# Hybrid diffusion block: another order of work on VectorE in the decay stage and on GpSimd in the W stage of gated DeltaNet

## Chip, cores and metric

The kernel runs on one core of a Trainium2 chip. The metric is the device time of one launch in microseconds (us).

## What is computed

Two layers of a diffusion backbone over 512 latent tokens and 256 context tokens of width 1024. Each layer mixes the tokens with three groups of heads (gated DeltaNet or GDN, latent attention, HGRN2) and then runs a squared-ReLU MLP. The change lies in GDN alone, which is run forward (d = 0) and backward (d = 1) over the tokens. The reference, cut to that part (per head, chunks of c tokens):

```python
gcum = cumsum(log_a)                                  # within a chunk
decay = exp(where(incl, gcum[:, None] - gcum[None, :], -inf))
kb = k * beta[:, None]
lower = where(strict, (kb @ k.T) * decay, 0.0)
t_inv = inverse(eye + lower)
u = t_inv @ (v * beta[:, None])
w = t_inv @ (kb * exp(gcum)[:, None])
k_end = k * exp(g_last - gcum)[:, None]
q_att = (q @ k.T) * decay
q_dec = q * exp(gcum)[:, None]
def step(s, ...):                                     # one chunk after the other
    v_new = u - w @ s
    o = q_dec @ s + q_att @ v_new
    return s * exp(g_last) + k_end.T @ v_new, o
```

In the second layer the context tokens need no output, so their q_att and q_dec are left out there.

## The kernel before

It is written by hand, one instruction stream for each engine, with semaphores between them. An engine works its stream in the order in which it is written. There are six chunks (NC) of 128 tokens, of which chunks 0 and 1 are context, and four heads (H) that are worked on side by side; chunks_out(l) is all six in layer 0 and chunks 2 to 5 in layer 1. A [128, 4 x 128] tile of one chunk takes one bank of PSUM. Fp32 matmuls are issued in two parts each, so the four heads of one product show as 8 matmuls in the trace.

GDN runs for each layer l and direction d through these stages:

- **Decay stage.** For each chunk ci TensorE writes three banks, 3 * (ci % 2) and the two after it: the sums of log decays (L658), k k^T (L660) and, where output is wanted, k q^T (L662). It waits for p1_done of chunk ci - 2 first, as that chunk used the same banks. In layer 0 TensorE also does a piece of another job in each step, ada_point (L567, L574: the modulation of the layers, whose weights SyncE loads at L379). GpSimd writes masks plus decays (mask_and, L434, two ops per chunk). VectorE's exponents(ci) (L1474, L1476) combines these with the first bank; ScalarE takes the exponential (L1168, L1170); VectorE's matrices(ci) (four products at L1484 and one at L1487) makes N_ and att and increments p1_done. VectorE's order is exponents of two chunks, then matrices of the same two.
- **Inversion.** When all six are done, transposes (L669) and merges of blocks (L679, L686, L691) give the inverse in TT.
- **W stage.** GpSimd makes kbg(ci) = k beta exp(g) in one of two buffers (L454); TensorE writes the log decays once more (L702) and W = kbg x TT (L705); ScalarE takes the exponential of the first into T_ (L1183) and copies the second, negated, into N_ (L1184); GpSimd multiplies T_ by the queries (L446, decayed_queries). From chunk 2 on kbg waits for TensorE to be through with chunk ci - 2. At present GpSimd's order is kbg(ci), then decayed_queries(ci - 1).
- **Recurrence.** TensorE waits for all decayed queries, and for GpSimd's vb (L462) and kend (L469), and then goes over the chunks one by one (L720 to L738), with ScalarE and VectorE in the loop.

Of the kernel before, what the change touches and what calls it, by code (L numbers as in the profile page):

```python
# [17 lines left out]
NC = TOK // 128  # L18
# [45 lines left out]
def number(table, layer, what, i=0):  # L64

    return layer * len(table) + table.index((what, i))
# [12 lines left out]
def trunk_program(nc, x, ctx, c, c_ctx, w_ada, b_ada, norm_mix_pre, norm_mix_post, norm_mlp_pre, norm_mlp_post,  # L79
# [6 lines left out]
    with stack:  # L86
# [150 lines left out]
        def chunks_out(l):  # L237
            return [ci for ci in range(NC) if ci * 128 >= lo_of(l)]
# [22 lines left out]
        def outs_upto(l, ci):  # L261

            return len([c for c in chunks_out(l) if c <= ci])
# [13 lines left out]
        def o_count(l, d, n):  # L277

            full = 2 * NC * l
            outs = [ci in chunks_out(l) for ci in order(d)]  # L280
            return full + d * len(chunks_out(l)) + sum(outs[:n + 1])
# [122 lines left out]
        @block.gpsimd  # L404
        def _(pool):
            count = [0]

            def link(ins):
                count[0] += 1
                ins.then_inc(pool_step, 1)  # L410
                pool.wait_ge(pool_step, count[0])

            pool.wait_ge(rows_clear, 1)
            load_rows(pool, 1, rows1_in)
            for l in range(DEPTH):

                if l:
                    pool.wait_ge(la_ready, l)
                pool.dma_start(alog[:, :], gdn_a_log[l].rearrange("d h -> (d h)").partition_broadcast(128)).then_inc(vec_in, 16)
                pool.dma_start(dtb[:, :], gdn_dt_bias[l].rearrange("d h -> (d h)").partition_broadcast(128)).then_inc(vec_in, 16)  # L420

                pool.wait_ge(gs_ready, l + 1)
                for d in range(2):
                    base = NC * (2 * l + d)
                    for ci in range(NC):
                        if ci >= 2:
                            pool.wait_ge(p1_exp_in, base + ci - 1)
                        elif ci == 0 and d == 0:
                            pool.wait_ge(gemm_evac, number(UNITS, l, "vtr", NC - 1) + 1)
                            pool.wait_ge(l2_done, 8 * (l + 1))  # L430
                        elif ci == 0:
                            pool.wait_ge(o_out, o_count(l, 0, NC - 1))
                        def mask_and(out, mask, col):
                            return nc.gpsimd.tensor_tensor(out, mask.unsqueeze(1).to_broadcast([128, H, 128]),  # L434
                                                           col.unsqueeze(2).to_broadcast([128, H, 128]), ALU.add)
                        last = mask_and(T_[:, 2 + ci % 2], madd[1 - d], g_[:, ci, d, :])
                        if ci in chunks_out(l):
                            last = mask_and(TT[:, 2 + ci % 2], madd[d], ng[:, ci, d, :])
                        last.then_inc(gmask_ready, 1)
                    pool.wait_ge(p1_done, base + NC)  # L440
                    for ci in range(NC):
                        nc.gpsimd.tensor_copy(TT[:, ci], ident.unsqueeze(1).to_broadcast([128, H, 128])).then_inc(eye_ready, 1)
                    def decayed_queries(ci):

                        pool.wait_ge(eg_exp, o_count(l, d, -1) + outs_upto(l, ci))
                        nc.gpsimd.tensor_tensor(T_[:, ci], T_[:, ci], qT[:, :, 128 * ci:128 * ci + 128], ALU.mult).then_inc(qd_ready, 1)  # L446
                    pool.wait_ge(gemm_evac, number(UNITS, l, "vtr", NC - 1) + 1)
                    pool.wait_ge(tt_evac, NTT * (2 * l + d) + NTT)
                    if d == 1:
                        pool.wait_ge(u_out, (NC - 1) * (2 * l + 1))  # L450
                    for ci in range(NC):
                        if ci >= 2:
                            pool.wait_ge(w_out_s, base + ci - 1)
                        nc.gpsimd.tensor_tensor(kbg[ci % 2], ktok[:, ci], bg[:, ci, d, :].unsqueeze(2).to_broadcast([128, H, 128]),  # L454
                                                ALU.mult).then_inc(kbg_ready, 1)
                        if ci - 1 in chunks_out(l):
                            decayed_queries(ci - 1)
                    decayed_queries(NC - 1)
                    for n, ci in enumerate(order(d)):
                        if n >= 2:  # L460
                            pool.wait_ge(v_out, base + n - 1)
                        nc.gpsimd.tensor_tensor(vb[n % 2], vtok[:, ci], beta[:, ci, d, :].unsqueeze(2).to_broadcast([128, H, 128]),  # L462
                                                ALU.mult).then_inc(vb_ready, 1)
                        if n < NC - 1:
                            if n < 2:
                                pool.wait_ge(w_out_s, base + NC - 1 + n)
                            else:
                                pool.wait_ge(u_out, (NC - 1) * (2 * l + d) + n - 1)
                            nc.gpsimd.tensor_tensor(kend[n % 2], ktok[:, ci], kd[:, ci, d, :].unsqueeze(2).to_broadcast([128, H, 128]),  # L469
                                                    ALU.mult).then_inc(kend_ready, 1)  # L470

                pool.wait_ge(ho_evac, o_count(l, 1, NC - 1))
                pool.dma_start(R[64:96, 7, 2 * TOK:2 * TOK + 2 * SEQ], k_rope).then_inc(rope_in, 16)

                pool.wait_ge(rope_done, 5 * l + 1)
                for h in range(H):
                    ins = nc.gpsimd.tensor_copy(KH[64:96, h, :], KR[64:96, :])
                ins.then_inc(kr_copied, 1)

                lo = lo_of(l)  # L480
                pool.wait_ge(kr_copied, l + 1)
                pool.wait_ge(rope_done, 5 * (l + 1))
                pool.wait_ge(y_ready, 6 * (l + 1))
                for b in (0, 1, 2, 3, 6, 7):
                    link(nc.gpsimd.tensor_copy(y_high[b][:, lo:], Y[:, b, lo:]))
                    nc.gpsimd.tensor_tensor(Y_r[:, b, lo:], Y[:, b, lo:], y_high[b][:, lo:], ALU.subtract).then_inc(y_parts_early, 1)
                    if b == 0:
                        pool.wait_ge(out_high_ready, 4 * l + 1)
                        at = slot(l, "out", 0)
                        nc.gpsimd.tensor_tensor(ring_r[:, at, :], ring[:, at, :], out_w_high[0], ALU.subtract).then_inc(y_parts_early, 1)  # L490
# [830 lines left out]
        def _(dve):  # L1321
# [67 lines left out]
            for l in range(DEPTH):  # L1389
# [77 lines left out]
                for d in range(2):  # L1467
                    base = NC * (2 * l + d)

                    def exponents(ci):  # L1470
                        dve.wait_ge(p1_out, base + ci + 1)
                        G = ps[:, 3 * (ci % 2), :].rearrange("p (h d) -> p h d", h=H)
                        dve.wait_ge(gmask_ready, base + ci + 1)
                        last = v.tensor_tensor(T_[:, ci % 2], T_[:, 2 + ci % 2], G, ALU.subtract)  # L1474
                        if ci in chunks_out(l):
                            last = v.tensor_tensor(TT[:, ci % 2], G, TT[:, 2 + ci % 2], ALU.add)  # L1476
                        last.then_inc(p1_exp_in, 1)

                    def matrices(ci):

                        dve.wait_ge(p1_exp, base + ci + 1)
                        KK, QK = 3 * (ci % 2) + 1, 3 * (ci % 2) + 2
                        for h in range(H):
                            last = v.scalar_tensor_tensor(N_[:, ci, h, :], ps[:, KK, 128 * h:128 * h + 128], nbeta[:, ci, d, h:h + 1],  # L1484
                                                          T_[:, ci % 2, h, :], ALU.mult, ALU.mult)
                        if ci in chunks_out(l):
                            last = v.tensor_tensor(att[:, ci], ps[:, QK, :].rearrange("p (h d) -> p h d", h=H), TT[:, ci % 2], ALU.mult)  # L1487
                        last.then_inc(p1_done, 1)
                    for ci in range(0, NC, 2):
                        exponents(ci)  # L1490
                        exponents(ci + 1)
                        matrices(ci)
                        matrices(ci + 1)
                    bb = NB * (2 * l + d)
                    mT, mTT = (over_heads(masks[:, i, :]) for i in ((0, 7) if d == 0 else (7, 0)))
                    dve.wait_ge(eye_ready, 2 * NC * (2 * l + d) + 2 * NC)
# [261 lines left out]
```

## Time and profile before

| | us |
|---|---|
| median of 3 runs | 3168.28 |
| lowest, highest | 3162.87, 3174.23 |
| the profiled execution, device time | 3162.87 |
| its span, first to last instruction | 3161.1 |
| TensorE matmul busy | 2895.8 (92%) |
| VectorE busy | 1257.6 (40%) |
| ScalarE busy | 840.9 (27%) |
| GpSimd busy | 206.4 (7%) |
| mean granted TensorE clock | 0.962 of 2.4 GHz |

Busy shares are means over the whole span; the stages differ. GpSimd has only 7% in all, but nearly all of its work falls into the stages described above. In the rows below a time in front is the start in us from the begin of the span, the number after it is the duration; the bracket at the end gives the idle time of that engine just before, and what ended it. PE is TensorE, PEld its weight loads, DVE VectorE, ACT ScalarE, POOL GpSimd, SPq SyncE's DMA queue. The name region stands for the big buffer R in which N_, T_, TT and att lie.

### The profile page before, as it was taken

Reading aid. Unit: us, or ns where it says so; the run is one execution under the profiler, and the core shown is the slowest. Engines: PE = TensorE matmul, PEld = TensorE weight load, DVE = VectorE, ACT = ScalarE, POOL = GpSimd, SP = SyncE. Lnnn points to the kernel's source line nnn. Section 1 sums busy time; section 2 is a strip of 40 time slices with the busy share of each in tenths; the row PEclk is TensorE's granted clock in tenths of the full one; section 3 lists DMA queues with packets and bytes.
Section 4 is the critical chain, followed back from the end, with each engine's and each line's share of the span. In section 5 each row is a group of like instructions: output and inputs, shape, how many; then the busy total and the mean of one; then the engine's idle time right before and its main releaser. Section 6 shows DMA issues by size and latency. Waiting matters only on the chain. (4 is left out here: it accounts for less than half of the span.)

```text
span 3161.1 us, 35784 instructions
## 1 busy us (share of the span) xinstructions
PE 2895.8 (92%) x15708; PEld 2250.3 (71%) x15708; DVE 1257.6 (40%) x1855; ACT 840.9 (27%) x1188; POOL 206.4 (7%) x214
## 2 busy tenths in 40 slices
PE   8978989999998997999999897888899888989997
PEld 4647878656884775888888564878746665668886
DVE  2336354101772515232433333636301654354444
ACT  4161212111013534212212415111120015442222
POOL 1001312000001200000000000131200002000000
PEclk9989999999999999999999998999999999999998
DMA  6111130311331010112112010000021001122331
GB/s 213 41 40 55 54 107 18 103 40 53 107 109 43 1 54 27 60 61 67 60 61 67 27 54 27 1 1 1 1 63 44 14 6 40 54 67 94 104 96 53
DMA packets 143361, 173.09 MB, mean 55 GB/s; under 512 B 5398, under 2 KB 116760, under 8 KB 143207
## 3 DMA queue, kind: packets, MB, share of 16 engines
q1 hardware_dynamic: 142256, 170.36, 16.5%
q8 instruction: 124, 2.03, 0.3%
q0 software_dynamic: 672, 0.37, 0.1%
q14 instruction: 30, 0.25, 0.0%
q10 hardware_dynamic: 279, 0.09, 0.0%
HBM read 168.71 MB, written 2.10 MB: 54 GB/s over the span
## 5 line engine op out<-in xcount | busy, mean ns | idle before, releaser
L518 PE MATMUL ps<-modulated,weights 128*128 128x512 f32 (+3 forms) x1920 | 661.9, 507 | 17.8 <-ACT modulated L1058 10.2
L518 PEld LDWEIGHTS ps<-modulated,weights 128*128 128x128 f32 (+1 forms) x1920 | 368.6, 192 | 306.1 <-issue 278.4
L946 PE MATMUL ps<-region_r 128*128 128x512 f32 (+1 forms) x1536 | 378.8, 355 | 0.0
L946 PEld LDWEIGHTS ps<-region_r 128*128 128x128 f32 x1536 | 271.9, 188 | 45.2
L946 PE MATMUL ps<-modulated_r,region_r 128*128 128x512 f32 (+1 forms) x768 | 235.8, 362 | 21.8 <-DVE modulated_r L1690 21.7
L946 PE MATMUL ps<-mixed_r,weights_r 128*128 128x512 f32 (+1 forms) x768 | 234.5, 360 | 0.0
L946 PE MATMUL ps<-region_r,weights_r 128*128 128x512 f32 (+1 forms) x768 | 232.8, 358 | 0.0
L946 PE MATMUL ps<-mixed_r,region_r 128*128 128x512 f32 (+1 forms) x768 | 231.6, 357 | 0.0
L1348 DVE TENSOR_TENSOR weights_r<-weights,region_r 128x2048 fp32r<-128x2048 f32 x64 | 146.4, 2288 | 148.0 <-ACT region_r L1034 148.0
L686 PE MATMUL ps<-region,mixed 128*128 128x128 f32 x1728 | 194.9, 275 | 0.0
L686 PEld LDWEIGHTS ps<-region,mixed 128*128 128x128 f32 x1728 | 193.9, 192 | 0.0
L946 PEld LDWEIGHTS ps<-modulated_r,region_r 128*128 128x128 f32 x768 | 145.1, 190 | 51.5 <-issue 15.6
L1510 DVE TENSOR_TENSOR region<-ps,region 128x512 f32<-128x512 f32 x216 | 147.9, 691 | 38.9 <-PE ps L686 38.7
L946 PEld LDWEIGHTS ps<-mixed_r,region_r 128*128 128x128 f32 x768 | 146.2, 190 | 21.8
L946 PEld LDWEIGHTS ps<-mixed_r,weights_r 128*128 128x128 f32 x768 | 145.6, 190 | 21.2
L946 PEld LDWEIGHTS ps<-region_r,weights_r 128*128 128x128 f32 x768 | 144.2, 188 | 20.7
L789 PEld LDWEIGHTS ps<-region 128*128 128x128 f32 x1120 | 128.5, 191 | 34.3 <-DVE region L1570 24.4
L789 PE MATMUL ps<-region 128*128 128x128 f32 (+1 forms) x1120 | 133.6, 277 | 19.2 <-DVE region L1570 18.3
L1701 DVE TENSOR_TENSOR region_r<-region 128x768 fp32r<-128x768 f32 (+1 forms) x64 | 52.8, 826 | 220.4 <-ACT region L1300 220.4
L1300 ACT ACTIVATE region<-ps,cst 128x768 f32<-128x768 f32 (+1 forms) x64 | 50.9, 796 | 334.3 <-PE ps L946 334.3
L434 POOL TENSOR_TENSOR region<-k_f_sb,gdn_small 128x512 f32<-128x512 f32 x44 | 44.7, 1040 | 1216.1 <-ACT region L1160 1149.7
L1034 ACT ACTIVATE region_r<-weights 128x2048 fp32r<-128x2048 f32 x64 | 122.0, 1907 | 0.0
(279 smaller groups left out, 3846.2 us busy)
## 6 DMA issues: line engine op xcount, KB each, us to landing
weights<-in_w_mlp SPq DMA_DIRECT2D x64, 1024.0 KB, 5.3
weights<-in_w_ada SPq DMA_DIRECT2D x40, 1024.0 KB, 5.3
weights<-in_w_in SPq DMA_DIRECT2D x34, 1024.0 KB, 5.2
region<-in_w_ada SPq DMA_DIRECT2D x8, 1024.0 KB, 17.2
weights<-in_w_out SPq DMA_DIRECT2D x8, 1024.0 KB, 5.2
modulated<-in_x SPq DMA_DIRECT2D x2, 1024.0 KB, 9.9
out<-region SPq DMA_DIRECT2D x4, 512.0 KB, 2.6
weights<-in_w_in SPq DMA_DIRECT2D x2, 640.0 KB, 5.2
```

Of the source, the lines that this page charges most:

```text
L434: return nc.gpsimd.tensor_tensor(out, mask.unsqueeze(1).to_broadcast([128, H, 128]), col.unsqueeze(2).to_broadcast([128, H, 128]), ALU.add)
L518: last = mm(dst[0:m, CTX + a:CTX + b], w[:, k, m0:m0 + m], rhs[:, k, a:b], start=(first and k == 0), stop=(final and k == ks - 1))
L686: last = mm(ps[:, ci, 128 * h:128 * h + 128], Woff[ci][:, h, :], x[:, h, :], start=True, stop=True)
L789: last = mm(ps[:, bank, first:first + 64 * ne].rearrange("p (e n s) -> p e n s", e=ne, n=blocks_of), HK[d][:, h, 128 * ci:128 * ci + 128], ...
L946: last = mm(dst[:, CTX + a:CTX + b], w[:, k, m], r[:, a:b], start=(k == 0 and r is r_low), stop=(k == KB - 1 and w is low))
L1034: af(w_high[j % 2], ring[:, n % NSLOT, :], ACT.Copy).then_inc(w_high_ready, 1)
L1300: copied(l, what, u, af(hid[:, b, lo:], src, ACT.Relu, bias=zero_col))
L1348: v.tensor_tensor(ring_r[:, at, :], ring[:, at, :], w_high[j % 2], ALU.subtract).then_inc(w_low_ready, 1)
L1510: v.tensor_tensor((T_ if k == 3 else TT)[:, ci], o, T_[:, ci], ALU.add).then_inc(t_ready, 1)
L1701: v.tensor_tensor(hid_high[:, b, lo:], z, z, ALU.mult)
```

## The change

Two orders of instructions are changed, and no instruction is added or removed. On GpSimd, in the W stage, decayed_queries(ci) comes right behind kbg(ci), ahead of kbg(ci + 1); the three waits that stood before the loop stand in its first pass. On VectorE, in the decay stage, the order exponents 0, 1, matrices 0, 1, exponents 2, 3, matrices 2, 3 and so on becomes exponents 0, 1, matrices 0, exponents 2, matrices 1, exponents 3, matrices 2 and so on.

```diff
@@ GpSimd, W stage
-                    def decayed_queries(ci):
-
-                        pool.wait_ge(eg_exp, o_count(l, d, -1) + outs_upto(l, ci))
-                        nc.gpsimd.tensor_tensor(T_[:, ci], T_[:, ci], qT[:, :, 128 * ci:128 * ci + 128], ALU.mult).then_inc(qd_ready, 1)
-                    pool.wait_ge(gemm_evac, number(UNITS, l, "vtr", NC - 1) + 1)
-                    pool.wait_ge(tt_evac, NTT * (2 * l + d) + NTT)
-                    if d == 1:
-                        pool.wait_ge(u_out, (NC - 1) * (2 * l + 1))
                     for ci in range(NC):
+                        if ci == 0:
+                            pool.wait_ge(gemm_evac, number(UNITS, l, "vtr", NC - 1) + 1)
+                            pool.wait_ge(tt_evac, NTT * (2 * l + d) + NTT)
+                            if d == 1:
+                                pool.wait_ge(u_out, (NC - 1) * (2 * l + 1))
                         if ci >= 2:
                             pool.wait_ge(w_out_s, base + ci - 1)
                         nc.gpsimd.tensor_tensor(kbg[ci % 2], ktok[:, ci], bg[:, ci, d, :].unsqueeze(2).to_broadcast([128, H, 128]),
                                                 ALU.mult).then_inc(kbg_ready, 1)
-                        if ci - 1 in chunks_out(l):
-                            decayed_queries(ci - 1)
-                    decayed_queries(NC - 1)
+                        if ci not in chunks_out(l):
+                            continue
+                        pool.wait_ge(eg_exp, o_count(l, d, -1) + outs_upto(l, ci))
+                        nc.gpsimd.tensor_tensor(T_[:, ci], T_[:, ci], qT[:, :, 128 * ci:128 * ci + 128], ALU.mult).then_inc(qd_ready, 1)
@@ VectorE, decay stage
-                    for ci in range(0, NC, 2):
+                    for ci in range(NC):
                         exponents(ci)
-                        exponents(ci + 1)
-                        matrices(ci)
-                        matrices(ci + 1)
+                        if ci:
+                            matrices(ci - 1)
+                    matrices(NC - 1)
```

## Rows read from the trace of the kernel before

**Rows 1.** The page: the chain that ended last, shares of the span by engine.
```profile
PE 24%; DVE 3%; issue 3%; ACT 1%; POOL 0%; ACTq 0%; DVEq 0%
```

**Rows 2.** Windows: from:to, length, busy (x instructions) of PE, PEld, DVE, ACT, POOL; clock, DMA.
```profile
232.60:269.50 36.90, 25.63 (x204) 19.91 (x200) 17.52 (x42) 8.98 (x15) 11.26 (x12) 0.94 0.43 143
349.30:365.00 15.70, 12.34 (x100) 11.23 (x101) 0.00 (x0) 7.57 (x14) 13.72 (x13) 1.00 0.00 1
...
1972.20:2000.10 27.90, 18.31 (x128) 17.77 (x128) 15.12 (x38) 6.79 (x11) 10.14 (x10) 0.86 0.00 1
```

**Rows 3.** Timeline of the decay stage, layer 0, forward.
```profile
242.33 1.11 DVE L1484 SCALAR_TENSOR_TENSOR region<-ps,gdn_small,region 128x128 f32<-128x128 f32 x4
242.74 0.19 PEld L567 LDWEIGHTS ps<-weights,silu_c 128*32 128x32 f32 x8 [3.48 <-DVE region L1487]
...
246.44 0.97 PEld L574 LDWEIGHTS ps<-row_select,weights 128*128 128x128 f32 x8
...
246.75 0.69 DVE L1474 TENSOR_TENSOR region<-region,ps 128x512 f32<-128x512 f32 x1 [2.71 <-PE ps L662]
...
251.41 0.69 DVE L1474 TENSOR_TENSOR region<-region,ps 128x512 f32<-128x512 f32 x1 [3.37 <-PE ps L662]
...
254.66 0.23 PEld L567 LDWEIGHTS ps<-weights,silu_c 128*32 128x32 f32 x8 [3.48 <-DVE region L1487]
...
260.25 0.69 DVE L1474 TENSOR_TENSOR region<-region,ps 128x512 f32<-128x512 f32 x1 [4.29 <-PE ps L662]
```

**Rows 4.** Timeline of the decay stage, layer 1, forward.
```profile
1976.78 2.15 DVE L1484 SCALAR_TENSOR_TENSOR region<-ps,gdn_small,region 128x128 f32<-128x128 f32 x8
...
1977.95 1.42 PEld L658 LDWEIGHTS ps<-k_f_sb,gdn_small 128*128 128x128 f32 x8 [2.01 <-DVE region L1484]
...
1982.26 0.97 PEld L658 LDWEIGHTS ps<-k_f_sb,gdn_small 128*128 128x128 f32 x8
...
1982.57 0.69 DVE L1474 TENSOR_TENSOR region<-region,ps 128x512 f32<-128x512 f32 x1 [3.63 <-PE ps L662]
...
1985.24 0.69 DVE L1474 TENSOR_TENSOR region<-region,ps 128x512 f32<-128x512 f32 x1 [1.39 <-PE ps L662]
...
1986.45 1.12 DVE L1484 SCALAR_TENSOR_TENSOR region<-ps,gdn_small,region 128x128 f32<-128x128 f32 x4
...
1988.22 1.44 PEld L658 LDWEIGHTS ps<-k_f_sb,gdn_small 128*128 128x128 f32 x8 [3.20 <-DVE region L1487]
```

**Rows 5.** Timeline of the W stage, layer 0, forward: its first chunks, and its end.
```profile
349.48 2.04 POOL L454 TENSOR_TENSOR mixed<-region,gdn_small 128x512 f32<-128x512 f32 x2 [76.56 <-ACT region L1178]
...
350.57 1.16 PE L705 MATMUL ps<-region,mixed 128*128 128x128 f32 x8
...
351.77 0.69 ACT L1183 ACTIVATE region<-ps,cst 128x512 f32<-128x512 f32 x1 [2.43 <-PE ps L705]
...
352.53 1.27 POOL L446 TENSOR_TENSOR region<-region 128x512 f32<-128x512 f32 x1 [1.01 <-ACT region L1183]
...
353.75 1.04 POOL L454 TENSOR_TENSOR mixed<-region,gdn_small 128x512 f32<-128x512 f32 x1
...
364.71 1.04 POOL L462 TENSOR_TENSOR mixed<-region,gdn_small 128x512 f32<-128x512 f32 x1
```

**Rows 6.** Timeline of the W stage, layer 1, forward: first decayed queries, first vb.
```profile
2085.93 1.27 POOL L446 TENSOR_TENSOR region<-region 128x512 f32<-128x512 f32 x1 [1.42 <-ACT region L1183]
...
2093.65 1.04 POOL L462 TENSOR_TENSOR mixed<-region,gdn_small 128x512 f32<-128x512 f32 x1
```

**Rows 7.** Idle before TensorE's L705; SyncE's waits, 225 to 620 us; L720 at half clock.
```profile
  POOL mixed L454: 13.5, 28
...
SPq L379 <- PE ps L574: 338.0, 12, 110.2
...
542.47 2.08 PE L720 MATMUL ps<-mixed,region 128*128 128x128 f32 x8
```

## Prediction

> **What bounds the kernel now.** I read the views in this order. The page first: the span is 3161.1 us, and of what its chain that ended last names, TensorE holds 24% of the span against 3% for VectorE and none for GpSimd [rows 1]. So a change pays or costs by how long TensorE is made to wait. The diff touches two stretches of the GDN part, each run four times (two layers, two directions), so next came the windows over those stretches [rows 2]: the decay stage (the loop that fills N_ and att) and the W stage (the loop that fills N_ with the W matrices and T_ with decayed queries). In the decay stage TensorE is busy 25.6 of 36.9 us and its granted clock is 0.94 (layer 0) or 0.86 (layer 1), so there are waits and stretches at 1.2 GHz. In the W stage GpSimd is busy 13.7 of 15.7 us: its queue sets the pace there, TensorE follows. Then the timeline of each stretch, to see who releases whom.
>
> Decay stage, layer 0 [rows 3]: TensorE waits 3.48 us before chunk 2 and again before chunk 4, and not at all before chunks 3 and 5. The reader is to see why: VectorE does matrices(1) at 242.33, long before TensorE has finished chunk 2, so chunk 3 may start at once (246.44). Layer 1 has the same shape [rows 4]: chunk 3 starts at 1982.26 behind chunk 2 without a wait, chunk 4 waits 3.20 us.
>
> W stage, layer 0 [rows 5]: GpSimd makes kbg(0), kbg(1), then queries(0), then kbg(2) and so on. While it works on one, TensorE and ScalarE work on the other, and a chunk costs about the sum of GpSimd's two products. The rows also hold one full trip without overlap: kbg(0) starts at 349.48, its matmul at 350.57, ScalarE's exponential at 351.77, queries(0) at 352.53, kbg(2) at 353.75.
>
> **VectorE's order (decay stage).** Nothing is added or removed; matrices(1) and matrices(3) move behind exponents(2) and exponents(4). TensorE's chunk 3 waits for matrices(1), since it writes the same banks; exponents(2) waits for TensorE's chunk 2. So TensorE, having finished chunk 2, now waits for exponents(2) and matrices(1), and the same again between chunks 4 and 5. Queued behind the waiting VectorE instruction is nothing but that matrices call; ScalarE's exponential of chunk 1 and GpSimd's masks were let go by exponents(1), which keeps its place. The waits that exist (before chunks 2 and 4, and at the end) stay as they are.
> Price, layer 0: from the start of exponents(3) to TensorE's start on chunk 4 it is 254.66 - 251.41 = 3.25 us. Put behind exponents(2) at 246.75 this gives 250.00, where chunk 3 started at 246.44: 3.56 us later [rows 3]. Chunk 5 the same. Twice 3.56 in each of two directions: 14.2 us.
> Price, layer 1: chunk 1 is a context chunk with no att product. exponents(2) takes 1986.45 - 1985.24 = 1.21 us as exponents(3) does, four products and the release 1977.95 - 1976.78 = 1.17 us: 1982.57 + 2.38 = 1984.95 against 1982.26, 2.69 us. Chunk 5 waits for a full matrices(3): 1988.22 - 1985.24 = 2.98, and TensorE's start lay 0.31 us before that of the exponents, so 3.29 us [rows 4]. Together 5.98, twice: 12.0 us. The edit: 26.2 us.
> Could it cost nothing? Only if TensorE had something else to wait for there, and before chunk 3 the trace has no wait in any of the four.
>
> **GpSimd's order (W stage).** Again the same instructions; queries(ci) moves ahead of kbg(ci+1). It needs ScalarE's exponential of chunk ci, which comes only after TensorE's W matmul of chunk ci, which needs kbg(ci). So the trip shown above is made in full for each chunk: 1.09 + 1.20 + 0.76 + 1.22 = 4.27 us from one kbg to the next [rows 5]. Behind the waiting product stand kbg(ci+1), for which TensorE waits, and finally the first vb, for which TensorE's recurrence waits. TensorE's other matmul of the chunk (the decays, L702) is hidden beneath the trip.
> Price, layer 0: before, the first kbg to the first vb took 364.71 - 349.48 = 15.23 us; after, 6 x 4.27 = 25.6: 10.4 us. Layer 1 has queries for four chunks alone: before, from queries(2) to vb 2093.65 - 2085.93 = 7.72 us [rows 6]; after, 1.22 + 3 x 4.27 = 14.0: 6.3 us. Both directions: 33.4 us. The last queries no longer follow the last but one on GpSimd, which is already in this count.
> Moving the three waits inside the loop to ci == 0 changes nothing: same waits, same place in the queue.
> Is something ahead that takes the delay up? The weight loads don't: SyncE waits 338.0 us for TensorE's L574 in this part of the program [rows 7]. The recurrence behind starts from vb and is a chain through TensorE. I take nothing back.
>
> **The clock.** Both edits give TensorE new gaps. What a gap does: in the decay stages eight waits stand before chunks 2 and 4 (four of them in rows 3 and 4, the other direction repeats them). After one (242.74) the granted clock stays at 2.4 GHz and the chunk takes 4.01 us to the next exponents; after the seven others it goes to 1.2 GHz for a while, and the chunk takes 260.25 - 254.66 = 5.59 us, or in layer 1 4.62 instead of 2.98 [rows 3, 4]. So a fall costs about 1.6 us. The change makes eight new waits of this length; seven falls make 8 x 7/8 x 1.6 = 11.2 us. Bounds: 0, and chunks 3 to 5 wholly at 1.2 GHz, which doubles them: in layer 0 an even chunk has 4.01 and an odd one 251.41 - 246.44 = 4.97, so twice (4.97 + 4.01 + 4.97), in layer 1 twice 3 x 2.98, less the 1.6 already paid in each stage, 39 us.
> In the W stage the gap is shorter, 2.3 us in every 4.27. The nearest rows speak both ways: gaps of 2.01 us in layer 1 were followed by 1.2 GHz [rows 4], the present W stages with gaps under 1 us stay at 1.00 [rows 2]. At 1.2 GHz the eight matmuls of a chunk take 2.08 us [rows 7] in place of 1.16 [rows 5], and only those of W are on the trip; two such groups, 4.2 us, still fit into a trip of 4.27 + 0.92. So 0.92 us for each of the 16 chunks that wait. Bounds 0 and 14.7; between rows that speak both ways I take six tenths, 9 us.
> The Trainium skill, page "TensorE: Matmul & The Clock Gate" (section Terms, the entry of the throttled time), prices the lower clock at the throttled time times one half. By that rule six tenths of the 79 us of the new W stages would cost 24 us, by the rows 9; it is rival (b).
>
> **The sum.** 26.2 + 33.4 + 11.2 + 9 = 79.8 us. The profiled execution took 3162.87 us, 1.8 us outside its span, and is the fastest of the three; on it the sum gives 3242.7, on the median 3168.28 it gives 3248.1. I say 3246. That is 2.5% slower.
>
> **Rivals.**
> (a) Only the queues count, the clock hardly reacts: 59.6 us, 3223 to 3228. For it: one of eight waits had no fall, and the W stage stands at 1.00. Against it: seven of eight. Chance 0.12.
> (b) At the lower clock all of TensorE's work in the W stage is paid, the hidden matmuls too: the new W stages take twice 25.6 and twice 14.0, 79 us, and six tenths of that at half speed are 24 us in place of 9. The sum is then 94.6 us, 3258 to 3263. For it: the decays are issued right behind W and double too. Against it: the fit of 4.2 us into the trip, above. Chance 0.10.
> (c) The lower clock becomes the rule in both stretches: 59.6 + 39 + 14.7 = 113 us, 3276 to 3281. It would need that the clock doesn't come back between two gaps; in the decay stage it came back within the chunk behind the gap each time. Chance 0.14.
> (d) One of the two reorderings doesn't bite, because TensorE waits for something else in that place. If the decay stage is free: 33.4 + 9 = 42 us, 3205 to 3211; if the W stage is: 37 us, 3200 to 3206. Against it: in the W stage TensorE waited 28 times for L454 already [rows 7], and the banks force matrices(1) before chunk 3. Chance 0.05.
> (e) On the other side, not slower: the recurrence behind the W stage takes the delay up, because it waits for something with a time of its own, a weight load above all. It decides once such a wait exceeds the 17.5 us (7.1 + 10.4, layer 0, one direction) by which TensorE comes later; the time then stays near 3168. Against it: the loads wait for TensorE [rows 7]. Chance 0.03, of which 0.01 for a gain by over 0.3%.
> The forecast itself, two full reorderings with some falls, 3230 to 3257: chance 0.56.
>
> **Range.** From (a) to the lower end of (c): 3221 to 3275. It leaves out (d), (e) and most of (c), some 2 in 10. Within 0.3% (about 9.5 us, what a measurement of this kernel can tell from no change) 0.02, faster 0.01, slower 0.97.
>
> **What the profile after would show.** Decay stage: TensorE waits for VectorE's att product (in layer 1 once for its scalar product) before every chunk from 2 on, not before 2 and 4 alone; the stage in layer 0 some 7 us longer plus falls. W stage: each of the 20 decayed-query products is preceded by about 2 us of idle GpSimd released by ScalarE (some 40 us in all), TensorE's W matmuls wait about 2.3 us each for kbg, and the stage takes some 26 us in layer 0. More half-clock stretches in both. It is wrong if the chunk trip in the W stage comes out far from 4.27 us, if chunk 3 starts right behind chunk 2, or if the clock in the W stages stays at 1.00 or goes down for good.

## The result, and the profile after

The changed kernel takes 3255.0 us (median of four runs, 3250.05 to 3262.53) against 3165.57 us before (median of four): ratio 1.0281, 95% interval 1.0255 to 1.0306, 89 us slower. Run again beside the first group of experiments below, it took 3262.59 against 3157.65, 1.0323 (1.0296 to 1.0349), 105 us. The profiled execution took 3268.93 us, 14 us over its median, and the stage figures below are its own; how the 89 us between the medians divide among the stages was not profiled.

Windows over the stages of the changed kernel (from:to, length, busy time of PE, PEld, DVE, ACT and POOL, then the granted clock and the DMA share). In each half: decay, W (first kbg to first vb), recurrence; the first three lines are layer 0 forward, the last three layer 1 forward.

```profile
233.01:278.05 45.04, 27.73 (x204) 22.21 (x201) 17.52 (x42) 8.99 (x15) 11.21 (x12) 0.90 0.33 117
358.01:385.64 27.63, 16.86 (x96) 15.17 (x96) 0.00 (x0) 7.53 (x13) 13.56 (x12) 0.74 0.00 0
385.64:432.12 46.48, 42.11 (x288) 33.64 (x288) 8.64 (x22) 5.05 (x9) 11.30 (x12) 0.82 0.36 125
...
2034.25:2071.93 37.68, 22.78 (x128) 21.72 (x128) 15.13 (x38) 6.80 (x11) 10.12 (x10) 0.76 0.00 1
2151.92:2174.48 22.56, 13.51 (x80) 12.56 (x80) 0.00 (x0) 5.89 (x10) 11.07 (x11) 0.75 0.00 0
2174.48:2213.68 39.20, 31.71 (x192) 29.57 (x192) 7.26 (x20) 3.58 (x6) 11.25 (x12) 0.71 0.00 1
```

The recurrence of layer 0 forward, and the same windows of layer 1, in the kernel before:

```profile
364.71:404.38 39.67, 35.29 (x288) 28.67 (x288) 8.64 (x22) 5.05 (x9) 11.24 (x12) 1.00 0.42 147
...
2080.07:2093.65 13.58, 9.76 (x80) 9.21 (x80) 0.00 (x0) 5.90 (x10) 11.01 (x10) 1.00 0.00 0
2093.65:2128.44 34.79, 27.30 (x192) 25.36 (x192) 7.26 (x20) 3.58 (x6) 11.28 (x12) 0.85 0.00 1
```

Against [rows 2] and the lines just above, VectorE, ScalarE and GpSimd are busy for the same time as before in every stage; only the lengths and the clock have changed. Windows of all twelve stages added up give this table, in us, with the part at 1.2 GHz in brackets, which is twice (1 - clock) times the length. The inversion between decay and W takes 319.8 to 319.9 us in every kernel of this study.

| kernel, one profiled execution | decay x4 | W x4 | recurrence x4 |
|---|---|---|---|
| before | 131.8 (28) | 57.6 (0) | 150.3 (24) |
| changed | 172.2 (67) | 98.0 (44) | 170.2 (75) |
| difference | 40.4 | 40.3 | 19.9 |

That is 100.6 of the 106.0 us by which the span grew; 4.8 us of the rest lie between the two layers' GDN parts, where nothing was changed, and go with a clock that was low for longer there (99 against 85 us at 1.2 GHz).

In the recurrence the low clock can be seen to come in from the W stage. Layer 0 forward, either side of the first vb:

```profile
378.00:385.64 7.64, 4.21 (x19) 3.62 (x17) 0.00 (x0) 2.83 (x5) 3.48 (x3) 0.50 0.00 0
385.64:401.90 16.26, 14.79 (x64) 10.90 (x64) 1.38 (x2) 1.09 (x2) 6.55 (x8) 0.50 0.32 108
```

In all four passes of the changed kernel such a stretch at 1.2 GHz begins 1.0 to 7.9 us ahead of the first vb and reaches 13 to 23 us behind it. In the kernel before, layer 0 forward has none, and the other three have one that begins 0.7 to 0.9 us behind the first vb and is 3.4 or 10.2 us long.

The order that the diff made can be read in the timeline of the decay stage, layer 0 forward, chunks 2 and 3 (start, duration; idle before and its releaser):

```profile
243.12 0.19 PEld L565 LDWEIGHTS ps<-weights,silu_c 128*32 128x32 f32 x8 [3.48 <-DVE region L1485]
...
247.13 0.69 DVE L1472 TENSOR_TENSOR region<-region,ps 128x512 f32<-128x512 f32 x1 [4.34 <-PE ps L660]
...
250.10 0.97 PEld L572 LDWEIGHTS ps<-row_select,weights 128*128 128x128 f32 x8 [3.20 <-DVE region L1485]
```

and of the W stage (L451 makes kbg, L703 is the W matmul, L1181 the exponential, L456 the decayed queries):

```profile
358.01 1.04 POOL L451 TENSOR_TENSOR mixed<-region,gdn_small 128x512 f32<-128x512 f32 x1 [76.57 <-ACT region L1176]
...
360.30 0.69 ACT L1181 ACTIVATE region<-ps,cst 128x512 f32<-128x512 f32 x1 [2.43 <-PE ps L703]
...
361.07 1.26 POOL L456 TENSOR_TENSOR region<-region 128x512 f32<-128x512 f32 x1 [2.01 <-ACT region L1181]
362.29 1.04 POOL L451 TENSOR_TENSOR mixed<-region,gdn_small 128x512 f32<-128x512 f32 x1
...
366.59 1.04 POOL L451 TENSOR_TENSOR mixed<-region,gdn_small 128x512 f32<-128x512 f32 x1
367.68 2.08 PE L703 MATMUL ps<-region,mixed 128*128 128x128 f32 x8 [1.40 <-POOL mixed L451]
...
371.78 1.04 POOL L451 TENSOR_TENSOR mixed<-region,gdn_small 128x512 f32<-128x512 f32 x1
```

Where [rows 3] had chunk 3 begin at 246.44 without a wait, it now waits 3.20 us for matrices(1). Where [rows 5] had a second kbg at once, it comes 4.28 us after the first, then 4.30, then, with the W matmul at 1.2 GHz (2.08 in place of 1.16 us), 5.19.

### The profile page after: what moved, and what is told of

Its sections match the earlier page's. It is cut to its first block and busy times, and to the rows that moved or that the text cites. A ratio compares the mean times of both kernels' runs of the same rounds, so it can differ in the third digit from the quotient of the medians.

```text
span 3267.1 us, 35784 instructions
## 1 busy us (share of the span) xinstructions
PE 2953.7 (90%) x15708; PEld 2296.7 (70%) x15708; DVE 1258.3 (39%) x1855; ACT 840.7 (26%) x1188; POOL 206.7 (6%) x214
## 5 line engine op out<-in xcount | busy, mean ns | idle before, releaser
L944 PEld LDWEIGHTS ps<-mixed_r,region_r 128*128 128x128 f32 x768 | 146.0, 190 | 20.8
## 6 DMA issues: line engine op xcount, KB each, us to landing
modulated<-in_x SPq DMA_DIRECT2D x2, 1024.0 KB, 10.1
```

The costliest lines, as they stand in the source:

```text
L944: last = mm(dst[:, CTX + a:CTX + b], w[:, k, m], r[:, a:b], start=(k == 0 and r is r_low), stop=(k == KB - 1 and w is low))
```

## The experiments

They ran in three groups, each on a chip of its own and together with the kernel before. A difference in us is one between medians; the ratio is formed from all the runs of both kernels and can stand for a few us more or less, and where it does both are given. Stage figures are from each kernel's one profiled execution, in us, with the part at 1.2 GHz in brackets. How far one execution can be trusted: the W stages of the kernel before, of decay_one_by_one and of one_by_one_rows_early have the same instructions in the same order, and their recurrences took 150.3, 154.5 and 155.5 us.

**w_order_only.** The kernel before with the GpSimd part of the diff alone.

> Only GpSimd's new order in the W stage; VectorE's order in the decay stage as before. Theory A (two independent chains of waits, plus the clock): the four W stages together grow from 57.6 us by 33 us from the trip and some 7 to 9 us from the lower clock, the decay stages keep their 131.8 us, and the recurrences behind grow too, by up to the 20 us that the changed kernel shows, because they begin at the lower clock. Total 45 to 62 us over the kernel before. Theory B (the recurrence's 20 us come from the other edit, or from the two together): total 40 to 43 us, recurrences within 3 us of 150.3 us.

Measured: 3202.08 us, ratio 1.0149 (1.0123 to 1.0176), 44 us, or 47 by the ratio. Stages: decay 132.8 (31), W 94.3 (25), recurrence 160.0 (50). The recurrences grew by 10 us with this edit alone, so theory B falls; but that is half of the 20 us. The total is at the lower edge of what A expected.

**decay_order_only.** The kernel before with the VectorE part alone.

> Only VectorE's new order in the decay stage; GpSimd's order as before. Theory A: the four decay stages grow from 131.8 us by 26 us of waits and 8 to 15 us of lower clock, W stages and recurrences keep their 57.6 and 150.3 us: total 34 to 42 us over the kernel before, and with the other edit alone it adds up to the changed kernel's 89 us. Theory B (the edits hide part of each other or add to each other): the two single gains don't add up to 89 us within 8 us.

Measured: 3212.13 us, ratio 1.0171 (1.0145 to 1.0197), 54 us, more than expected. Stages: decay 174.5 (76), W 59.1 (4), recurrence 157.3 (41). The clock is worse than expected, and the recurrences, expected unchanged, took 7.0 us more, though the clock of the W stages ahead of them was 1.00 in three and 0.88 in one. In layer 0 forward TensorE was busy for 25.6 us of the decay stage before [rows 2]; with this edit the stage reads

```profile
233.49:282.40 48.91, 31.60 (x205) 24.57 (x201) 17.51 (x42) 8.99 (x15) 11.21 (x12) 0.80 0.31 108
```

The same matmuls keep TensorE busy 6 us longer. Added, the two halves give 44 + 54 = 98 us, or 47 + 54 = 101 by the ratios.

**both_again.** The changed kernel itself, beside its halves.

> The changed kernel again, beside the two halves of it on the same chip. 84 to 94 us over the kernel before. Its stages: decay 170 to 175 us, W 96 to 100 us, recurrence 160 to 172 us, of which the part at 1.2 GHz moves from execution to execution.

Measured: 105 us over before, 7 us more than the halves together and above the range I gave; by the ratios 102 against 101. Stages: decay 175.2 (74), W 98.7 (45), recurrence 168.2 (71). The edits add up as far as these runs can tell; the 7 us are within what the intervals leave open (each is some 8 us to either side). The recurrences add up too: 10 and 7 us alone, 17.9 together.

**filled_w_gaps.** The changed kernel with matmuls that nobody reads in TensorE's W stage gaps:

```diff
+                        if ci - 1 in chunks_out(l):
+                            for h in range(8):
+                                mm(ps[:, 5, 0:128], TT[:, ci, h % 4, :], TT[:, ci, h % 4, :], start=True, stop=True)
                         pe.wait_ge(kbg_ready, base + ci + 1)
```

> The changed kernel with eight matmuls of 128x128 more, into a bank that nobody reads, in each gap of TensorE in the W stage (1.78 us of work at 2.4 GHz in a gap of 2.3 us and more); the result doesn't use them. Theory A (the lower clock begins in the W stage's gaps and is carried into the recurrence): the clock is 2.4 GHz through the W stages, each of which takes the bare trips (25.6 and about 19.9 us, 91 us together against 98), and the recurrences come back to 150 to 158 us: 15 to 27 us faster than the changed kernel. Theory B (the recurrences are longer for a reason of their own, a wait or their own gaps): only the W stages gain, 5 to 9 us, and the recurrences stay at 165 to 170 us. Theory C (the extra matmuls stand in the way): W stages longer than 98 us.

Measured: 3239.07 us, ratio 1.0263 (1.0237 to 1.029), 23.5 us faster than both_again (19 by the ratios) with 128 more matmuls. Its W stage and recurrence in layer 0 forward, and the W stage of layer 1 backward:

```profile
364.03:389.71 25.68, 21.42 (x176) 20.08 (x176) 0.00 (x0) 7.54 (x13) 13.59 (x12) 1.00 0.00 1
389.71:430.73 41.02, 36.64 (x288) 29.48 (x288) 8.64 (x22) 5.05 (x9) 11.28 (x12) 0.96 0.41 142
...
2308.31:2328.23 19.92, 15.38 (x128) 14.65 (x128) 0.00 (x0) 5.89 (x10) 11.10 (x11) 1.00 0.01 1
```

At a clock of 1.00 the W stage takes 25.68 and 19.92 us, the bare trips. W together 92.7 (3) against 98.7 (45), recurrences 154.6 (34) against 168.2 (71): theory A. In all four passes the low stretch of the recurrence now begins behind the first vb, as in the kernel before. So of this clock 6.0 us were paid in the W stage itself and the larger part behind it. The decay stages, where nothing was filled, were 6.6 us shorter in this execution too (168.6 for 175.2), so some 20 us, not the whole difference between the two executions, can be put down to the fillers.

**filled_both_gaps.** The same, and eight more unread matmuls (into bank 7, `if 1 <= ci < NC - 1`) behind the matmuls of chunks 1 to 4 in the decay stage.

> The changed kernel with eight unread matmuls more in each gap of TensorE in the W stage, as in the run filled_w_gaps, and eight more in each gap before chunks 2 to 5 of the decay stage. Theory A (the decay stage's growth over the 26.2 us of waits is the lower clock, paid where TensorE comes out of a gap): the decay stages fall from some 172 us toward 131.8 + 26.2 = 158 us or below, as the falls that the kernel before has are filled too; W and recurrence as in that run (92.7 and 154.6 us): total 10 to 20 us under it. Theory B (the growth is waits that I have not counted): decay stages stay within 3 us of 168 to 175 us. In layer 1 the gap before chunk 2 is only 2.0 us and 1.78 us are put in, so little can be gained there.

Measured: ratio 1.0174 (1.0147 to 1.0202), 57 us over before. Each measured against the kernel before beside it, that is 24 us under filled_w_gaps, somewhat more than expected. Decay 152.0 (21), W 92.8 (3), recurrence 160.4 (48). The decay stages are 16.6 us under filled_w_gaps (168.6) and below 158, as theory A has it. Most of that is in layer 1, whose two stages take 30.5 us each where the changed kernel had 37.7 and 36.7. The recurrences, which were to stay at 154.6, took 5.8 us more.

The 57 us that remain are near the price of the waits alone, 59.6, but not for that reason alone: the stages grew by 20.2 (decay, which also lacks falls of the clock that the kernel before has), 35.2 (W) and 10.1 us (recurrence), 65.5 in all, and the rest of this execution, where nothing was changed, was 5.7 us shorter. With the W stages at 2.4 GHz, then, the recurrences took 154.6 in one kernel and 160.4 in the other: of the 17.9 us in both_again 8 to 14 came from the W stage's gaps, and 4 to 10 from falls of the clock behind it, which decay_order_only has too.

**decay_one_by_one.** Back to the kernel before, with the opposite order on VectorE:

```diff
-                    for ci in range(0, NC, 2):
-                        exponents(ci)
-                        exponents(ci + 1)
-                        matrices(ci)
-                        matrices(ci + 1)
+                    for ci in range(NC):
+                        exponents(ci)
+                        matrices(ci)
```

> The kernel before with VectorE's order exponents 0, matrices 0, exponents 1, matrices 1 and so on. Theory A (what counts is how early matrices(ci) comes, since TensorE's chunk ci + 2 waits for it): matrices(0) no longer waits for TensorE's chunk 1. Layer 0 is then set by TensorE's own 4.0 and 5.0 us per chunk, about 32 us per stage in place of 37 to 39, layer 1 by VectorE's round of exponents, ScalarE and matrices, 4.4 us, about 26 us in place of 27.8: decay stages 131.8 to 115-120 us, total 12 to 20 us faster than the kernel before. Theory B (any order other than pairs costs, because VectorE then waits for ScalarE in each chunk): decay stages 132 us or more, not faster.

Measured: 3167.12 us, ratio 1.0009 (0.999 to 1.0029), no gain. Layer 1's stages came out as expected (25.6 and 25.2 us); layer 0's took 39.6 and 39.2, where the kernel before has 36.9 and 39.3. Its timeline before chunk 2 says what I had overlooked:

```profile
244.28 0.57 ACT L1076 ACTIVATE weights<-ps 128x512 f32<-128x512 f32 x1
...
245.00 1.94 PE L567 MATMUL ps<-weights,silu_c 128*32 128x512 f32 x8 [3.77 <-ACT weights L1076]
```

matrices(0) had ended at 241.8 us. TensorE's even chunks also wait for ScalarE's copy of the modulation rows, which ScalarE has in its stream behind the exponential of the odd chunk before.

**queries_on_vector.** The kernel before, GpSimd's loop without the decayed queries, and VectorE with

```diff
+                    for ci in chunks_out(l):
+                        dve.wait_ge(eg_exp, o_count(l, d, -1) + outs_upto(l, ci))
+                        v.tensor_tensor(T_[:, ci], T_[:, ci], qT[:, :, 128 * ci:128 * ci + 128], ALU.mult).then_inc(qd_ready, 1)
```

> The kernel before with the decayed queries multiplied on VectorE (idle in the W stage) in place of GpSimd. Theory A (GpSimd's queue of two products per chunk sets the W stage's pace): TensorE's 1.78 us per chunk set it, TensorE starts the recurrence 1.5 to 2.5 us earlier in each of four stages: 4 to 12 us faster. Theory B (the trip is what counts before too): within 3 us of the kernel before. Its gaps before the recurrence are shorter, so fewer stretches at 1.2 GHz may follow.

Measured: 3158.97 us, ratio 0.9977 (0.9959 to 0.9996): 2 us faster, or 7 by the ratio. From the first kbg to the recurrence's first matmul the four stages take 54.2 us in place of 63.0, but the recurrences behind took 3 us more from there on.

**both_better_orders.** The two last edits together.

> The two edits of decay_one_by_one and queries_on_vector together. If they are independent the gains add up: 16 to 32 us faster than the kernel before, and 105 to 125 us faster than the changed kernel.

Measured: 3157.42 us, ratio 0.9978 (0.9956 to 1.0): 3 us, or 7 by the ratio, less than expected. Layer 0's decay stages took 38.9 and 37.6 us; the next run shows what still holds them, ScalarE's row copy.

**one_by_one_rows_early.** decay_one_by_one with ScalarE's row copy ahead of the odd chunk's exponential:

```diff
-                if p % 2 == 0 and p > first:
-                    g = ADA_FIRST + p // 2 - 1
-                    ada_rows(g, ring[:, LOADS.index((0, "ada", p - 1)) % NSLOT, :], 6)
+                if p % 2 == 1:
+                    g = ADA_FIRST + p // 2
+                    ada_rows(g, ring[:, LOADS.index((0, "ada", p)) % NSLOT, :], 6)
```

> decay_one_by_one, with ScalarE's copy of the modulation rows (L1076) moved one chunk earlier in its stream (ahead of the exponential of the odd chunk, not of the even one). Theory A (in decay_one_by_one layer 0 gained nothing because TensorE's even chunks then waited for that copy, which stands behind ScalarE's exponentials of the chunk before): layer 0's decay stages fall from 39 us to 31 to 34 us each, layer 1's stay at 25 to 26 us, decay stages together 113 to 120 us, total 8 to 20 us faster than the kernel before. Theory B (layer 0 is set by the round exponents, ScalarE, matrices, or by the clock): layer 0 stays at 37 us or more.

Measured: 3153.15 us, ratio 0.9967 (0.9945 to 0.9989). Layer 0's decay stages take 31.4 and 32.1 us, the four together 114.2 (9) in place of 131.8. The wait of decay_one_by_one is gone from the timeline:

```profile
239.80 0.68 DVE L1487 TENSOR_TENSOR region<-ps,region 128x512 f32<-128x512 f32 x1
...
240.53 0.16 PEld L567 LDWEIGHTS ps<-weights,silu_c 128*32 128x32 f32 x8 [0.83 <-DVE region L1487]
```

Of 17.6 us gained in the stage the whole kernel shows 10 by the ratio, 6 by the medians. In its execution the recurrences took 155.5 us in place of 150.3 and the W stages 59.1 in place of 57.6.

**three_moves.** That kernel and queries_on_vector together.

> one_by_one_rows_early and queries_on_vector together. If independent: decay 113 to 120 us, from the first kbg to the recurrence's first matmul 54 to 56 us in place of 63: 14 to 28 us faster than the kernel before.

Measured: 3138.65 us, ratio 0.9924 (0.9899 to 0.9949): 21 us faster than the kernel before, 24 by the ratio. Decay 114.6 us, from the first kbg to the recurrence's first matmul 54.9, both as expected.

**three_moves_filled.** Twelve unread matmuls more in the gap before the inversion and six in the gap before the recurrence.

> three_moves with 12 unread matmuls in TensorE's gap before the inversion and 6 in its gap before the recurrence. Theory A (the lower clock that follows these two gaps costs TensorE's time behind them): inversion and recurrence begin at 2.4 GHz, share at 1.2 GHz there down from some 40 us to under 20, 5 to 15 us faster than three_moves. Theory B: the inversion's first instructions wait for VectorE anyway and the recurrence falls later on its own: within 4 us of three_moves.

Measured: 3136.59 us, ratio 0.9925 (0.99 to 0.9949), no different from three_moves: theory A's clock, but theory B's time. Its four recurrences, from their first matmul, ran wholly at 2.4 GHz, 137.0 us in place of 149.2 (145.0 in the kernel before); one from layer 0 and one from layer 1:

```profile
358.53:396.94 38.41, 34.30 (x284) 28.48 (x280) 8.64 (x22) 5.38 (x9) 7.27 (x7) 1.00 0.44 152
...
2090.87:2120.94 30.07, 23.74 (x192) 22.11 (x192) 7.26 (x20) 3.58 (x6) 7.95 (x8) 1.00 0.00 1
```

The inversions took 319.8 us as everywhere. In the same execution the untouched stretch between the two layers' GDN parts took 1409 us in place of 1377, at 0.95 instead of 0.97; in the other executions of this study it took 1377 to 1395. Whether that goes with the fillers or is scatter from execution to execution, these runs don't decide.

## Why the prediction was right, and where it wasn't

The direction, the size and the waits that both orders make held: 3246 was forecast, 3255 measured, and 79.8 us against 89. One cost was left out, and that the total came so near owes something to luck: in the profiled execution, 14 us over its median, the three stages grew by 100.6 us, 20.8 more than the sum. By its steps:

- **VectorE's order, 26.2 us.** In layer 1 right: the wait is 2.61 us before chunk 3 and 3.20 before chunk 5, for 2.69 and 3.29 of delay. In layer 0 a little too high. I put the 3.25 us that pass before an even chunk in front of an odd one; an odd chunk is let go 2.97 us after its exponents (250.10 - 247.13), so it costs 3.28 and not 3.56. The 0.28 us are ScalarE's row copy, the second thing for which an even chunk waits, and the same copy later stopped decay_one_by_one. The term is 25.1 us.
- **GpSimd's order, 33.4 us.** Right: the trip is 4.28 us for 4.27, and the bare stages 25.68 and 19.92 us stand in filled_w_gaps, for 25.6 and 13.58 + 6.3. One argument for it was misread: the 28 waits for L454 in [rows 7] count each wait of TensorE twice, for its weight load and for its matmul, and are 14.
- **The clock in the decay stage, 11.2 us.** Measured 40.4 - 25.1 = 15.3 in the profile after, and 17.6 in decay_order_only (174.5 - 131.8 - 25.1). Up to the wait that ends the stage the clock falls 14 times in the profile after, for 7 before, as counted; but four of the 14 stretches at 1.2 GHz last twice as long as the others, where before none does. With the ends of the stages that is 67 to 76 us at 1.2 GHz in place of 28.
- **The clock in the W stage, 9 us.** Measured 98.0 - 91.2 = 6.8, where 91.2 is twice 25.68 + 19.92. 45% of the stage ran at the lower clock, where I had taken 60%. The price of a chunk there was right: the trip at 1.2 GHz, 366.59 to 371.78, took 5.19 us, 0.92 more than 4.27.
- **The recurrence, which I priced at nothing: the step that failed.** I asked what it could take up and not what it could lose. It took 19.9 us more (17.9 in both_again), at 75 us of 1.2 GHz in place of 24. The low clock comes in from the W stage's gaps: with these filled the recurrences took 154.6 and 160.4 us, so that 8 to 14 of both_again's 17.9 us go. What lets the clock fall oftener behind the W stage for the other 4 to 10 us stays open. Of the 20.8 us between the sum and the profile after, this step is 19.9 and the decay stage's clock 4.1; against that, VectorE's order and the W stage's clock came out 3.3 lower together.
- **Rival (a), queues alone.** Excluded for the kernel as it is: 111 and 119 us of the decay and W stages ran at 1.2 GHz in its two profiles, for 28. filled_both_gaps comes near its sum, 57 us for 59.6, in part because other differences cancel.
- **Rival (b), all matmuls of the W stage paid at the lower clock.** Fell: 44 us at 1.2 GHz would be 22 by half, 6.8 were paid, because the decays (L700) lie beneath the trip. The Trainium skill, page "TensorE: Matmul & The Clock Gate" (section Terms), prices such time by one half. The trace lies below it in every stage: in the W stages as just said, in the decay stages 39 us more at 1.2 GHz, 19.5 by the rule, 15.3 measured, and in the recurrences, the nearest, 51 us more, 26 by the rule, 19.9 measured.
- **Rivals (c), (d), (e).** Every decay and W stage had stretches at both levels (clock 0.74 to 0.90), so (c) was not reached. Both reorderings bite alone, 44 and 54 us, so (d) fell. Nothing was taken up, so (e) fell.

Of what I said the profile would show, GpSimd's idle time before the decayed queries is 47.1 us over 20, somewhat over the 40: before a decayed query GpSimd waits 2.01 us on a trip at 2.4 GHz and 2.93 on one with the W matmul at 1.2 GHz. The W stages of layer 0 took 27.6 and 27.0 us for some 26, and its decay stages grew by 8.2 and 13.5 us.

## What to carry to other kernels

Where engines work round a ring of buffers, put the work that lets another engine go on ahead of the work that must itself wait for that engine; read off the timeline what each instruction waits for, and price a reordering as one full trip per round less what the old order took. List everything that the released engine waits for: the second-latest wait can stop the repair, as ScalarE's row copy did. And price TensorE's new gaps twice, once as waits and once in the stage behind them, which may begin at the lower clock.

## What the runs showed that I hadn't expected

TensorE doing more was faster: 128 more fp32 products in the W stage's gaps made the kernel 19 to 23.5 us shorter. In the decay, W and recurrence stages 93 us less were spent at 1.2 GHz (190 in both_again, 97 in filled_w_gaps), 15 of them in the decay stages, where nothing was filled. Nor had I expected that a low clock in one stage (0.74 in the W stage) would be carried so far into the next (0.82 in place of 1.00). And a gain in one stage isn't safe: the decay stages won 17.6 us in one_by_one_rows_early and the kernel some 10 or less.
